# Start of the local attention: order of K's, Q's and V's hi and lo parts on VectorE and ScalarE

### Which function is being tuned?

```python
def rms_norm(x, g):
    xf = x.astype(jnp.float32)
    y = xf * lax.rsqrt(jnp.mean(xf * xf, axis=-1, keepdims=True) + RMS_EPS)
    return (y * g.astype(jnp.float32)).astype(x.dtype)

def swa_mixer(h, w_qkv, sinks, w_o):
    ...
    qkv = h @ w_qkv
    q, k, v = jnp.split(qkv, [SWA_HEADS * HD, (SWA_HEADS + KV) * HD], axis=-1)
    ...
    s = jnp.einsum('bnqkgd,bnskd->bnkgqs', q, kb).astype(jnp.float32) * (HD ** -0.5)
    ...
    logits = jnp.where(mask[None, :, None, None], s + bias, NEG)
    m = jnp.maximum(jnp.max(logits, axis=-1, keepdims=True), sink)
    p = jnp.exp(logits - m)
    probs = p / (jnp.sum(p, axis=-1, keepdims=True) + jnp.exp(sink - m))
    o = jnp.einsum('bnkgqs,bnskd->bnqkgd', probs.astype(vb.dtype), vb)
    return o.reshape(B_, T, SWA_HEADS * HD) @ w_o
```

### Which lines change?

The two memsets of the zeros beside V and the negated sinks move from the start of `swa` on DVE into the stage `in`, ahead of the seventh lo part of x. Of K's lo parts, DVE now subtracts two (`kl` 0,0 and 1,1) before and one (`kl` 0,1) after the first rescaling of the queries; the fourth becomes a copy on ACT (`kl2`). Weight tile 1 of the queries is split ahead of the parts of the second half of the queries of pair 0, on both engines. The parts of V are made inside j = -1, the hi ones on ACT at s = 2 and the lo ones on DVE at s = 3. The orders in which steps are counted (`plan`) and the waits of PE are changed to match.

```diff
@@ in_dve
             if k == 1:
                 make_lo(dve, T_V)
+            elif k == 6:
+                zeros_beside_v(dve)
@@ swa_act
             act.wait_ge(*sw.act("k", h))
             act.e.activation(kst[h][0][rows_of(1 - h), :], f(kst[h][0][rows_of(h), :]),
                              ACT.Copy).then_inc(*sw.act.one("k2", h))
-        for i in range(2):
-            queries(0, i)
+            if h == 0:
+                queries(0, 0)
         make_hi(act, T_Q[1])
-        for i in range(2):
-            src, d = v_blocks(i, 0)
-            act.wait_ge(*sw.pe("vt", i))
-            act.wait_ge(*sw.dve("vz0", 0))
-            act.e.activation(d, src, ACT.Copy).then_inc(*sw.act.one("vh", i))
+        act.wait_ge(*sw.dve("kl", 1, 1))
+        act.e.activation(kst[1][1][rows_of(0), :], f(kst[1][1][rows_of(1), :]), ACT.Copy).then_inc(*sw.act.one("kl2"))
+        queries(0, 1)
         for j in range(-1, 9):
             for s in range(8):
                 now, nxt, far = 0 <= j < 8, j + 1 < 8, j + 2 < 8
+                if s == 2 and j < 0:
+                    for i in range(2):
+                        src, d = v_blocks(i, 0)
+                        act.wait_ge(*sw.pe("vt", i))
+                        act.wait_ge(*sw.dve("vz0", 0))
+                        act.e.activation(d, src, ACT.Copy).then_inc(*sw.act.one("vh", i))
@@
+    def zeros_beside_v(dve):
+        for x in range(2):
+            dve.e.memset(f(vz[x][:, :, 64:128]), 0.0).then_inc(*sw.dve.one("vz0", x))
+        dve.wait_ge(*consts.at(5))
+        dve.e.tensor_scalar(nsink, SINK, -1.0, None, ALU.mult).then_inc(*sw.dve.one("nsink"))
+
@@ swa_dve
-        dve.wait_ge(*consts.at(5))
-        dve.e.tensor_scalar(nsink, SINK, -1.0, None, ALU.mult).then_inc(*sw.dve.one("nsink"))
-        for x in range(2):
-            dve.e.memset(f(vz[x][:, :, 64:128]), 0.0).then_inc(*sw.dve.one("vz0", x))
-        for h in range(2):
-            for z in range(2):
-                dve.wait_ge(*sw.act("k", h))
-                dve.e.tensor_tensor(kst[h][1][rows_of(z), :], R[0][rows_of(h), :], f(kst[h][0][rows_of(h), :]),
-                                    ALU.subtract).then_inc(*sw.dve.one("kl", h, z))
-        for i in range(2):
-            by_row(0, i)
-            queries(0, i)
+        def k_lo(h, z):
+            dve.wait_ge(*sw.act("k", h))
+            dve.e.tensor_tensor(kst[h][1][rows_of(z), :], R[0][rows_of(h), :], f(kst[h][0][rows_of(h), :]),
+                                ALU.subtract).then_inc(*sw.dve.one("kl", h, z))
+
+        k_lo(0, 0)
+        k_lo(1, 1)
+        by_row(0, 0)
+        k_lo(0, 1)
+        queries(0, 0)
+        by_row(0, 1)
         make_lo(dve, T_Q[1])
-        for i in range(2):
-            dve.wait_ge(*sw.act("vh", i))
-            dve.wait_ge(*sw.dve("vz0", 1))
-            src, d0 = v_blocks(i, 0)
-            dve.e.tensor_tensor(v_blocks(i, 1)[1], src, f(d0), ALU.subtract).then_inc(*sw.dve.one("vl", i))
+        queries(0, 1)
         for j in range(-1, 9):
             for s in range(8):
                 now, nxt, far = 0 <= j < 8, j + 1 < 8, j + 2 < 8
+                if s == 3 and j < 0:
+                    for i in range(2):
+                        dve.wait_ge(*sw.act("vh", i))
+                        dve.wait_ge(*sw.dve("vz0", 1))
+                        src, d0 = v_blocks(i, 0)
+                        dve.e.tensor_tensor(v_blocks(i, 1)[1], src, f(d0), ALU.subtract).then_inc(*sw.dve.one("vl", i))
@@ swa_pe
         claim(pe, B_L, 2)
-        pe.wait_ge(*sw.act("k2", 1))
-        pe.wait_ge(*sw.dve("kl", 1, 1))
+        pe.wait_ge(*sw.act("kl2"))
+        pe.wait_ge(*sw.dve("kl", 0, 1))
```

More of the change, by code:

```diff
@@ L583, in _program @@
     sw.pe.plan(("q", 0, 0), ("q", 0, 1), ("vt", 0), ("vt", 1))
[L584 to L587, removed]
+    sw.act.plan(("k", 0), ("k", 1), ("k2", 0), ("q", 0, 0, 0), ("q", 0, 0, 1), ("k2", 1), ("kl2",),
+                ("q", 0, 1, 0), ("q", 0, 1, 1))
+    sw.dve.plan(("vz0", 0), ("vz0", 1), ("nsink",), ("kl", 0, 0), ("kl", 1, 1), ("qr", 0, 0), ("kl", 0, 1),
+                ("q", 0, 0, 0), ("q", 0, 0, 1), ("qr", 0, 1), ("q", 0, 1, 0), ("q", 0, 1, 1))
     for j in range(-1, 9):
@@ L604, in _program @@
                 sw.act.plan(("turn", j, s))
+            if s == 2 and j < 0:
+                sw.act.plan(("vh", 0), ("vh", 1))
+            if s == 3 and j < 0:
+                sw.dve.plan(("vl", 0), ("vl", 1))
             if s == 1 and now:
@@ L854, in swa_dve @@
                     elif j == 0:
-                        dve.wait_ge(*sw.dve("kl", 1, 1))
+                        dve.wait_ge(*sw.dve("kl", 0, 1))
                         dve.wait_ge(*sw.pe("vt", 1))
```

### What does the profiler show before the change?

One profiled execution on the slowest core, in us unless ns is written; L12 is line 12 of the kernel. 1 busy time (PEld: TensorE's weight loads), 2 busy tenths in 40 slices (PEclk: granted clock), 3 DMA queues, 4 the chain that ended last, 5 costly groups with the idle time before them and its releaser, 6 DMA issues.

```text
span 2310.0 us, 27815 instructions
## 1 busy us (share of the span) xinstructions
PE 2225.8 (96%) x11316; PEld 1858.8 (80%) x11316; DVE 1452.7 (63%) x2316; ACT 969.9 (42%) x1518; POOL 214.6 (9%) x316
## 2 busy tenths in 40 slices
PE   7999999999999999999999999999998999799997
PEld 6898788888888888887888898788887786588886
DVE  7777445464564554567523227388887655699997
ACT  6777422111111111134422224367676222477785
POOL 0011000010010010100000014000000100111211
PEclk9999999999999999999999999999999999899998
DMA  3123611242343343333122112000001612799996
GB/s 145 46 69 97 225 48 55 80 136 92 99 137 91 101 137 96 105 105 71 51 78 87 42 37 88 28 1 1 1 1 46 250 55 110 300 393 386 386 381 201
DMA packets 79872, 280.64 MB, mean 121 GB/s; under 512 B 9936, under 2 KB 10224, under 8 KB 78592
## 3 DMA queue, kind: packets, MB, share of 16 engines
q1 hardware_dynamic: 48960, 172.84, 21.0%
q0 software_dynamic: 29632, 101.83, 14.0%
q10 hardware_dynamic: 1152, 4.19, 0.5%
HBM read 243.17 MB, written 35.66 MB: 121 GB/s over the span
## 4 chain that ended last, share of the span: by engine, by line
PE 86%; DVE 6%; ACT 4%; DMA 2%; issue 1%; POOLq 0%; SPq 0%; POOL 0%; ACTq 0%; DVEq 0%
PE psum L98 25%; PE psum L100 25%; PE psum L99 25%; PE psum L2454 2%; PE psum L2465 2%; ACT MP_hi L2555 1%; PE psum L961 1%; DVE MP_lo L2648 1%; ACT PB L2521 1%; DVE small L2601 1%; PE psum L934 1%; DMA tsl<-ts 1%; PE psum L3074 1%; PE psum L3280 1%; PE psum L3019 1%
## 5 line engine op out<-in xcount | busy, mean ns | idle before, releaser
L98 PE MATMUL psum<-U_hi,w_hi 128*128 128x512 f32 x688 | 272.1, 396 | 16.4 <-DVE w_lo L243 13.8
L234 ACT ACTIVATE w_hi<-raw 128x1024 fp32r<-128x1024 f32 (+2 forms) x163 | 162.6, 1002 | 278.9 <-PE psum L100 267.8
L99 PE MATMUL psum<-U_lo,w_hi 128*128 128x512 f32 x688 | 270.1, 393 | 0.0
L100 PE MATMUL psum<-U_hi,w_lo 128*128 128x512 f32 x688 | 269.8, 392 | 0.0
L243 DVE TENSOR_TENSOR w_lo<-raw,w_hi 128x1024 fp32r<-128x1024 f32 (+2 forms) x162 | 187.9, 1167 | 113.9 <-ACT w_hi L234 113.6
L98 PE MATMUL psum<-W_hi,w_hi 128*128 128x512 f32 x512 | 199.7, 390 | 0.9 <-DVE X L1075 0.9
L100 PE MATMUL psum<-W_hi,w_lo 128*128 128x512 f32 x512 | 199.3, 389 | 0.0
L99 PE MATMUL psum<-W_lo,w_hi 128*128 128x512 f32 x512 | 199.2, 389 | 0.0
L99 PE MATMUL psum<-a_lo,w_hi 128*128 128x512 f32 x512 | 199.2, 389 | 0.0
L98 PE MATMUL psum<-a_hi,w_hi 128*128 128x512 f32 x512 | 199.2, 389 | 0.0
L100 PE MATMUL psum<-a_hi,w_lo 128*128 128x512 f32 x512 | 199.2, 389 | 0.0
(11 more groups left out here) (437 smaller groups left out, 5186.9 us busy)
## 6 DMA issues: line engine op xcount, KB each, us to landing
rawe<-in_w_e SPq DMA_DIRECT2D x112, 512.0 KB, 15.7
mraw<-in_w_mod POOLq DMA_DIRECT2D x128, 256.0 KB, 3.0
rawx<-in_w_e SPq DMA_DIRECT2D x56, 512.0 KB, 16.0
raw<-in_w_up SPq DMA_DIRECT2D x32, 512.0 KB, 3.5
raw<-in_w_dn SPq DMA_DIRECT2D x32, 512.0 KB, 3.5
raw<-in_w_e SPq DMA_DIRECT2D x24, 512.0 KB, 15.3
X<-in_xT SPq DMA_DIRECT2D x8, 512.0 KB, 9.5
raw<-in_w_q SPq DMA_DIRECT2D x8, 512.0 KB, 5.0
```

Source lines behind the costliest of these rows:

```text
L98: e.matmul(o, l[0], r[0], start=first, stop=False, skip_group_check=skip)
L99: e.matmul(o, l[0], r[1], start=False, stop=False, skip_group_check=skip)
L100: return e.matmul(o, l[1], r[0], start=False, stop=last, skip_group_check=skip)
L234: act.e.activation(hi, src, ACT.Copy).then_inc(w_hi, 1)
```

### What were the times without the change?

| what | value |
|---|---|
| time, median of 3 runs | 2309.71 us (2309.17 to 2311.69) |
| the profiled execution: its time | 2311.87 us |
| the profiled execution: its span | 2310.0 us |
| busy, share of the span | PE 96%, DVE 63%, ACT 42% |
| chain of work that ended last | PE 86%, DVE 6%, ACT 4%, DMA 2% |
| PE busy, 10 to 30 us | 19.44 of 20.00 us, granted clock 1.00 |
| PE busy, 30 to 47 us | 17.00 of 17.00 us, granted clock 1.00 |
| PE busy, 47 to 53 us | 2.29 of 6.00 us, granted clock 0.93 |
| PE busy, 53 to 60 us | 7.00 of 7.00 us, granted clock 0.57 |
| PE busy, 60 to 71 us | 11.00 of 11.00 us, granted clock 1.00 |
| PE busy, 85 to 110 us | 25.00 of 25.00 us, granted clock 1.00 |

### Faster or slower?

Change in run time: -0.27%.

The changed kernel takes 2303.39 us, median of 12 runs (2301.22 to 2306.52), against 2309.55 us of the kernel before in the same session (12 runs, 2307.17 to 2312.18). The ratio is 0.9973, with a 95% interval of 0.9965 to 0.9980: faster by 6.2 us (the interval is 4.6 to 8.1 us), where 5.8 us less than the first median was forecast.

The account below looks back on a forecast made before the run. TensorE was taken to bound the kernel nearly everywhere, the change acting on one of its few holes: 3.0 us of earlier restart plus 2.9 us of clock, 5.9 us in all, forecast 2303.9 us, range 2301.8 to 2307.6.

Parts of the forecast that it names:

- TensorE's hole bounds the stretch and nearly closes: Start of local attention: query products with weight tile 1 start near 49.9 us instead of 52.9, 3.0 us sooner.
- the hole costs more than itself: Twenty products behind TensorE's wait for tile 1 take 6.62 us, the next twenty 3.70: 2.9 us of clock to win.
- V's parts are not wanted until later: V's parts, moved into the loop, are done near 56.5 us and wanted only at about 64 us.
- later stages shift as a whole: Stages after the start of attention are a chain started by it and should shift as a whole; no separate size.
- The price of the memsets ahead of the last squares: Memsets and negated sinks, about 1.1 us on VectorE, make TensorE wait some 0.6 us before the sums of squares.
- Two subtractions fewer on VectorE: Ahead of the first queries, VectorE has two subtractions fewer, K's parts being ready by then; no separate size.
- The way to the other side: Wait before sums lowers clock, later maxima hold TensorE: 2.9 + 2.9 + 1 us lost, near 2311 us; slower: chance 0.03.

### Why was the prediction right, and where a term was off?

The main cause: the lo part of the query weights' tile 1 is made 3.3 us sooner on VectorE (at 48.34 instead of 51.63 us), so TensorE no longer stands idle for 3.20 us at the start of the local attention, and its clock does not fall for that hole. The earlier restart is 3.30 us (the query products start at 49.61 instead of 52.91 us: the wait of 3.20 us and one of 0.51 us for the first queries are gone, less 0.45 us by which TensorE comes later to the sums of squares), the clock 2.79 us (the twenty products behind take 3.83 instead of 6.62 us), in sum 6.09 us of the 6.2 us by which the profiled spans and the medians of 12 runs differ.

- **That TensorE's hole bounds the stretch and nearly closes: right.** The forecast was a restart of the query products at 49.9 us; it came at 49.61, 0.05 us after VectorE ended the tile's lo part, with some 0.27 us of the hole left. With the split of tile 1 alone put back behind the queries, a wait of 2.65 us returned, 4.02 us of the stretch from the sums of squares to the first product that waits for the probabilities' lo part were lost, and the time was 2307.84 us, with a ratio to the kernel before of 1.0001 (0.9992 to 1.0010).
- **That the hole costs more than itself, 2.9 us by the clock: right.** With 14 matmuls whose result nothing reads put into the hole of the kernel before, and nothing else changed, the restart stayed where it was, the granted clock of 53 to 60 us was 1.00 instead of 0.57, and the stretch was 2.79 us shorter. The timed runs alone (0.9995, 0.9986 to 1.0004) could not have shown it; the trace does.
- **That V's parts are not wanted until later: right.** They end at 56.5 us and nothing waits; the first product with V starts at 66.68 us, where the forecast had about 64. The forecast named no price for having them early; put back ahead of the loop they held up the first maxima and cost 1.02 us.
- **That later stages shift as a whole: right for the profiled pair.** From the first product that waits for the probabilities' lo part to the end it is 2233.90 us before and 2233.79 us after. The executions of the experiments scatter there between 2230.3 and 2235.7 us, so the agreement to 0.11 us is partly luck; what holds without it is the 6.2 us between the medians of 12 runs.
- **The price of the memsets ahead of the last squares: mis-sized.** The forecast had TensorE wait 0.6 us before the sums of squares and start everything behind 0.6 us later. The wait recorded was 0.17 us (0.34 us by the distance of the starts, 0.56 instead of 0.22 us), and the sums started 0.45 us later than in the trace of before, a difference of which a part is scatter between executions. In two other kernels with the memsets in the new place TensorE waited for nothing there. So the sum was 5.9 us (the forecast time has 5.8) instead of 6.1 to 6.2.
- **Two subtractions fewer on VectorE: a step that the sum did not need.** The forecast counted on them to have K's parts ready. With the zeros, the negated sinks and K's fourth lo part back on VectorE, in the new order, the stretch was 40.93 us against 40.64 with the full change and 47.18 before: order alone is 6.25 of 6.54 us. The remaining 0.29 us are used up by the wait for the squares that the moved memsets bring: counted from the product ahead of the sums it is 41.15 us with order alone and 41.20 with the full change. So moving the work is not shown to have gained anything. Behind the new order VectorE has 1.92 us to wait for TensorE, in which nearly all of that work fits: with it back the query products start 0.30 us later.

The way to the other side, a clock brought down by the new wait before the sums, did not come: the wait was 0.17 us and the granted clock from 30 to 47 us was 1.00.

Changed alone in the kernel before, the order of tile 1 brought 4.22 us of the stretch (2304.68 us, ratio 0.9987, 0.9977 to 0.9996). It left waits of 0.8, 0.7 and 0.5 us: for the first maxima behind V's parts, for the tile, and for the first queries behind four lo parts of K. With V's and K's parts behind what is wanted sooner they are gone. That V's parts made the first was shown by putting them back; the new order of K's parts was not run alone.

### What carries over to other kernels?

Where the bounding engine waits once at the start of a loop, ask which of the pieces ahead of the awaited one are wanted later than it, and put those behind; here that alone, with no work taken away, brought 95% of the gain (6.25 of 6.54 us). Price a hole of TensorE by the stretch behind it too: compare the same products there with the next block of their kind, 6.62 against 3.70 us here. When executions scatter by more than the effect, measure a stretch between two landmarks of the traces, and start it ahead of all that the change touches: one product earlier, the gain of the moved work (0.29 us) was gone. Read a wait from the distance between starts as well: the recorded 0.17 us were 0.34.

### What did the runs show of the hardware?

The half clock does not have to begin within the idle time. In the kernel before TensorE was idle from about 49.7 to 52.91 us, and its granted clock was 1.00 from 51 to 52, 0.61 from 52 to 53 and 0.50 from 53 to 59 us, thus back at full only at 59 us. With the split of tile 1 put back behind the queries, the hole was 2.65 us and ended at 52.67 us. Then five matmuls ran at full speed and the sixth (53.93 us) met the fall, 0.34 us from the next one's start; the clock was 0.51 from 54 to 55 us and back within 57 to 58 us. The two holes differ by 0.55 us, and the price was 2.79 and 1.57 us, one trace each. From 15 to 110 us, waits of 0.36 to 0.85 us lowered the granted clock in no trace: it is 1.00 throughout in the six kernels that have waits of that size and neither of the two holes.

The two levels fit the Trainium skill, page "TensorE: Matmul & The Clock Gate", section "What's actually happening", which gives 1.2 and 2.4 GHz, says that activity releases the throttle, and lets the point of change differ from run to run because the gate's sampling does not start with the kernel. The traces agree with the levels (0.50 and 1.00). Whether the different moments of the two falls come from that sampling or from the different holes, one trace each does not tell.

For the pace of matmuls of 512 columns the same page, section "Wait — 56ns, not 53.3ns?", has 426.7 ns from start to start at the low level and 215.7 ns at the high one. The low figure agrees with the 0.43 us between query products at half clock (56.48, 56.91 and 57.34 us); at full clock this kernel shows 0.23 us (59.77, 60.00 and 60.23 us), a little above the page, and the measurement decides.
